# First norm's shift taken out of the transposed input and put into the projection biases; values of two groups projected first

**Profile.** How to read it: one execution, slowest core, us unless ns; L and a number is a source line. 1 busy time by engine, 2 the same in 40 slices (tenths; PEclk the granted TensorE clock), 3 DMA queues, 4 the chain that set the end, 5 groups by cost and what they waited for, 6 DMA issues and landing times.

```text
span 1067.7 us, 17173 instructions; the slowest of 8 cores (1054.1 to 1067.7 us)
## 1 busy us (share of the span) xinstructions
PE 970.5 (91%) x6032; PEld 484.6 (45%) x6032; DVE 474.5 (44%) x854; ACT 399.0 (37%) x648; POOL 212.2 (20%) x166
## 2 busy tenths in 40 slices
PE   2269998799978879999999999999999999999998
PEld 1124444455545644444444544444444444444443
DVE  1136746566556652222225663434343434343433
ACT  3156886566746652222226751111111111111110
POOL 3004224000100013443324453010601070000000
PEclk9979999989989689999999999999999999999999
DMA  9996826658695583110109973050403130000113
GB/s 185 179 165 120 188 72 100 119 112 176 121 158 149 153 143 63 40 40 20 40 1 238 295 142 115 1 79 2 158 1 55 25 119 1 1 1 20 68 71 158
DMA packets 61347, 103.90 MB, mean 97 GB/s; under 512 B 4304, under 2 KB 40272, under 8 KB 61264
## 3 DMA queue, kind: packets, MB, share of 16 engines
q0 software_dynamic: 31856, 32.25, 22.6%
q1 hardware_dynamic: 29408, 70.56, 20.6%
HBM read 122.45 MB, written 12.58 MB: 126 GB/s over the span
## 4 chain that ended last, share of the span: by engine, by line
PE 79%; DMA 8%; ACT 5%; DVE 3%; issue 3%; POOL 0%; another core or an unknown queue 0%; SPq 0%; DVEq 0%; ACTq 0%; POOLq 0%
PE ps_all L661 21%; PE ps_all L645 21%; PE ps_all L550 11%; DMA arena<-x 4%; PE ps_all L509 4%; PE ps_all L429 4%; PE ps_all L623 4%; DMA arena<-w_ada 3%; PE ps_all L595 3%; PE ps_all L592 3%; ACT arena L743 2%; PE ps_all L433 2%; PE ps_all L470 2%; PE ps_all L571 1%; PE ps_all L534 1%
## 5 line engine op out<-in xcount | busy, mean ns | idle before, releaser
L645 PE MATMUL ps_all<-arena 128*128 128x512 bf16 x1024 | 223.6, 379 | 0.0
L661 PE MATMUL ps_all<-arena 128*128 128x512 bf16 x1024 | 223.5, 379 | 0.0
L813 ACT ACTIVATE arena<-ps_all 128x512 f32<-128x512 f32 x128 | 76.4, 598 | 336.0 <-PE ps_all L645 334.3
L661 PEld LDWEIGHTS ps_all<-arena 128*128 128x128 bf16 x1024 | 100.4, 98 | 120.7
L645 PEld LDWEIGHTS ps_all<-arena 128*128 128x128 bf16 x1024 | 100.0, 98 | 120.5
L1059 DVE SCALAR_TENSOR_TENSOR arena<-ps_all,arena 128x512 bf16<-128x512 f32 x128 | 88.4, 691 | 140.0 <-ACT arena L813 140.0
L1075 DVE TENSOR_TENSOR arena<-ps_all,arena 128x512 f32<-128x512 f32 x128 | 88.5, 691 | 121.4 <-PE ps_all L661 121.4
L550 PE MATMUL ps_all<-arena 128*128 128x512 bf16 x512 | 118.1, 384 | 0.0
L1159 POOL TENSOR_TENSOR arena<-arena 128x1024 bf16<-128x1024 f32 x32 | 75.3, 2362 | 115.7 <-PE ps_all L661 73.4
L743 ACT ACTIVATE arena<-ps_all 128x1280 bf16<-128x1280 f32 (+1 forms) x64 | 77.5, 1211 | 52.7 <-PE ps_all L470 47.0
L429 PE MATMUL ps_all<-arena 128*128 128x512 bf16 (+1 forms) x288 | 69.7, 388 | 17.0 <-DMA arena<-w_in 14.0
(11 more groups left out here) (110 smaller groups left out, 1002.3 us busy)
## 6 DMA issues: line engine op xcount, KB each, us to landing
arena<-x SPq DMA_DIRECT2D x50, 512.0 KB, 7.5
arena<-w SPq DMA_DIRECT2D x32, 512.0 KB, 3.6
arena<-w_ada POOLq DMA_DIRECT2D x12, 1024.0 KB, 13.7
arena<-w POOLq DMA_DIRECT2D x32, 256.0 KB, 10.0
out<-arena SPq DMA_DIRECT2D x16, 512.0 KB, 2.6
arena<-w_in POOLq DMA_DIRECT2D x14, 512.0 KB, 27.4
scr_rows<-arena SPq DMA_DIRECT2D x32, 128.0 KB, 3.4
arena<-scr_rows SPq DMA_DIRECT2D x16, 256.0 KB, 2.8
```

What stands on the lines that cost most here:

```text
L645: ins = e.matmul(bank(n % 4), lhsT=W1q[qt % 2][:, kc, fc * 128:(fc + 1) * 128], rhs=h2T[:, kc, tb * 512:(tb + 1) * 512], start=(kc == 0), ...
L661: ins = e.matmul(bank(4 + n % 4), lhsT=aTq[i % 2][:, fc, tl * 128:(tl + 1) * 128], rhs=W2q[qt % 2][:, fc, hc], start=(fc == 0), stop=(fc = ...
L813: e.activation(out=sqf[n % 2], in_=bank(n % 4), func=AF.Square).then_inc(s_sqf)
```

**Starting point.**

| what | value |
|---|---|
| time, median of 3 runs | 1067.27 us (1066.24 to 1068.77) |
| the profiled execution | 1069.31 us |
| its span on the slowest core | 1067.7 us |
| spans of the 8 cores | 1054.1 to 1067.7 us |
| granted TensorE clock, by core | 0.971 to 0.982 |
| TensorE matmul busy | 970.5 us (91%) |
| VectorE busy | 474.5 us (44%) |
| ScalarE busy | 399.0 us (37%) |
| chain that ended last: TensorE / DMA / ScalarE / VectorE | 79% / 8% / 5% / 3% |
| of it: `arena<-x` and `arena<-w_ada` | 4% and 3% |
| loads of `w_ada`: 12, each 1024 KB in SBUF, landing | 13.7 us median |

**Reference program.**

```python
mod = jax.nn.silu(c) @ w_ada[l] + b_ada[l]
shift1, scale1, gate1, shift2, scale2, gate2 = [m[:, None, :] for m in jnp.split(mod, N_MOD, axis=-1)]
h = _rmsnorm(x, norm1_w[l]) * (1.0 + scale1) + shift1
z = h @ w_in[l] + b_in[l]
q, k, v, u, g_a, g_b = jnp.split(z, split_pts, axis=-1)
q = _rmsnorm(q.reshape(b, s, N_NA_HEADS, HEAD_DIM), q_norm_w[l])
k = _rmsnorm(k.reshape(b, s, N_NA_HEADS, HEAD_DIM), k_norm_w[l])
...
y_na = _neighbourhood_attention(q, k, v, rpb[l]) @ w_na_out[l]
y_fn = _fourier_mix(u) @ w_fn_out[l] + b_fn_out[l]
merged = jax.nn.sigmoid(g_a) * y_na + jax.nn.sigmoid(g_b) * y_fn
x = x + gate1 * (merged @ w_o[l])
...
```

**Patch.** The evictions of transposed x only scale. `hT_own` therefore holds the first norm's output without its shift. A new kind of step, `s`, computes the shift (`s0`, from the two `w_ada` blocks) and its products with the query weight (`s1`) and with the key and value weights (`s2`), 64, 32 and 64 matmuls of one column each, which are added to the biases in `bin_pp`. After the last projection of a group, VectorE adds the shift to that group of `hT_own` in place (step `A`), since later stages read it. The loads are put in another order, and so are the steps: the values of groups 0 and 1, then queries and keys of both. The evictions of query projections of group 0 wait for `s1`. The combined Fourier weight (`w` and `b` steps) moves from group 1 to group 2.

```diff
-    groups = [["q0", "q1", "q2", "k0", "q3", "k1", "v0", "k2", "v1", "k3", "v2", "v3"],
-              [kind + str(idx) for kind, idx in fold], [kind + str(idx) for kind, idx in qkv], last]
-    order = [(g, name) for g, names in enumerate(groups) for name in names]
+    order = [(g, f"v{i}") for g in (0, 1) for i in range(4)] + [(0, f"q{i}") for i in range(4)]
+    order += [(0, "s0"), (0, "s1")] + [(1, f"q{i}") for i in range(4)] + [(0, "s2")]
+    order += [(g, f"k{i}") for g in (0, 1) for i in range(4)]
+    order += [(2, name) for name in ["v0", "v1", "q0", "w0", "k0", "w1", "v2", "w2", "q1", "w3", "k1", "w4", "v3", "w5",
+                                     "q2", "w6", "k2", "w7", "b0", "q3", "k3"]]
+    order += [(3, name) for name in ["q0", "k0", "v0", "q1", "k1", "v1", "q2", "k2", "m0", "q3", "k3", "v2", "v3", "K0",
+                                     "K1", "V0", "K2", "K3", "m1", "V1"]]
...
-        put(base[2] - 3 + 3 * h, "E", h)
+        put(base[2] + 4 + 4 * h, "E", h)
...
-        if p - LAG in pend:
-            steps.append(("Q", pend.pop(p - LAG)))
+        for i in ((p - LAG,) if p - LAG not in held else ()) if p < s1 else (held[:2] if p == s1 else (p - s1 - 1 + held[2], p - LAG)):
+            if i in pend and (i not in held or i - held[0] <= p - s1 + 1):
+                steps.append(("Q", pend.pop(i)))
...
-        wada_buf = [V((14 + i * 8) * KB, [128, 8, 512], BF16) for i in range(4)]
+        wada_buf = [V(o * KB, [128, 8, 512], BF16) for o in (46, 54, 14, 22)]
...
-            for nb in range(4):
+            for nb in (2, 3):
                 e.wait_ge(s_wa[nb], 16)
...
+                    elif kind == "s":
+                        if idx == 0:
+                            tiles = [(wada_buf[nb], cb) for nb in (0, 1) for cb in range(4)]
+                            for nb in (0, 1):
+                                e.wait_ge(s_wa[nb], 16)
+                        else:
+                            tiles = [(Wqkv[n], cb) for n in ((0,), (1, 2))[idx - 1] for cb in range(4)]
+                            e.wait_ge(s_sh, 1)
+                            if idx == 2:
+                                e.wait_ge(s_win["k"], 32)
+                        for c, (w, cb) in enumerate(tiles):
+                            for kc in range(8):
+                                ins = e.matmul(out[:, c:c + 1], lhsT=w[:, kc, cb * 128:(cb + 1) * 128],
+                                               rhs=scb[:, kc:kc + 1] if idx == 0 else sh1b[:, kc:kc + 1], start=(kc == 0),
+                                               stop=(kc == 7))
...
+                    if p == FIRST[s[2]]:
+                        e.wait_ge(s_bq, 1 if s[2] == "q" else 2)
...
+                elif s[0] == "A":
+                    g = s[1]
+                    e.wait_ge(s_pj, LASTP[g] + 1)
+                    for kc in range(8):
+                        hs = hT_own[:, kc, g * 512:(g + 1) * 512]
+                        ins = e.tensor_scalar(out=hs, in0=hs, scalar1=sh1[:, kc:kc + 1], scalar2=None, op0=ALU.add)
+                    ins.then_inc(s_fix)
...
-                                              scalar1=gs1[:, kc:kc + 1], scalar2=sh1[:, kc:kc + 1], op0=ALU.mult,
-                                              op1=ALU.add)
+                                              scalar1=gs1[:, kc:kc + 1], scalar2=None, op0=ALU.mult)
...
+            wada_in(2)
+            wada_in(3)
+            halves_in(2, "v")
             for i in range(2):
                 e.dma_start(out=Wqkv[0][:, :, 256 * i:256 * i + 256],
                             in_=win_v[:, :, 256 * i:256 * i + 256]).then_inc(s_win["qr"[i]], 16)
-            for i, kind in ((1, "k"), (2, "v")):
-                for hf in range(2):
-                    ks = slice(4 * hf, 4 * hf + 4)
-                    e.dma_start(out=Wqkv[i][:, ks, :], in_=win_v[:, ks, i * 512:(i + 1) * 512]).then_inc(s_win[kind], 16)
+            wada_in(0)
+            wada_in(1)
+            halves_in(1, "k")
+            for hf in range(2):
+                gs = slice(2 * hf, 2 * hf + 2)
+                e.dma_start(out=wuT[:, gs, :], in_=wuT_v[:, gs, :]).then_inc(s_win["w"], 16)
...
-                    elif p in (16, 20):
+                    if p in (24, 28):
                         e.wait_ge(s_pj, p)
...
             for n in range(18):
                 if n == 4:
                     e.wait_ge(s_wa[3], 16)
+                if n == 8:
+                    e.wait_ge(s_wa[1], 16)
                 x_in(n)
```

More of the change, by code:

```diff
@@ L47, in put @@
         inject.setdefault(i, []).append(what)
-    cost = {"w": 0.2, "b": 0.2, "K": 0.5, "V": 0.5}
+    cost = {"w": 0.2, "b": 0.2, "K": 0.5, "V": 0.5, "s": 0.5}
     at = [0]
@@ L59, in phase_a_steps @@
     halo = next(i for i, (_, name) in enumerate(order) if name == "K0")
-    due = [(q, at[base[q // 2]] - 2 - 5 * (1 - q % 2)) for q in range(2, 8)] + [(8, at[halo] - 2), (9, at[-1] - 2), (10, at[-1] + 3)]
+    due = [(4, at[base[2]] - 4.5), (5, at[base[2]] - 1)]
+    due += [(q, at[base[q // 2]] - 2 - 5 * (1 - q % 2)) for q in range(6, 8)] + [(8, at[halo] - 2), (9, at[-1] - 2), (10, at[-1] + 3)]
     for q, t in due:
@@ L69, in phase_a_steps @@
     for h in range(8):
-        put(base[2] - 3 + 3 * h, "E", h)
+        put(base[2] + 4 + 4 * h, "E", h)
+    for q in (2, 3):
+        put(q - 1, "S", 2 * q)
+        put(q - 1, "S", 2 * q + 1)
+        put(q - 1, "L", q)
+        put(q - 1, "D", q)
+        put(q + 1, "B", q, 0)
+        put(q + 1, "B", q, 1)
+    for g in range(4):
+        put(min(max(i for i, (o, name) in enumerate(order) if o == g and name[0] in "qkv") + 4, len(order) + 1), "A", g)
+    held = [i for i, x in enumerate(order) if x[0] == 0 and x[1][0] == "q"]
+    s1 = order.index((0, "s1"))
     steps = [("B", 0, 0), ("B", 0, 1), ("B", 1, 0), ("B", 1, 1)]
@@ L164, in build_program @@
     NK = len(KJ)
-    EVP = {s[1]: n + 1 for n, s in enumerate(s for s in PROJ if s[5] < 0)}
+    EVP = {s[1]: n + 1 for n, s in enumerate(s for s in PROJ if s[5] < 0 and s[2] != "s")}
     FIRST = {kind: min(s[1] for s in PROJ if s[2] == kind) for kind in "qkvwbm"}
+    LASTP = [max(s[1] for s in PROJ if s[2] in "qkv" and s[4] == g) for g in range(4)]
     PM = [s[1] for s in PROJ if s[2] == "m"]
@@ L247, in build_program @@
         bu_bf = V(2576, [128, 4], BF16)
+        sh1b = V(2944, [128, 8], BF16)
         n1w32 = V(2592, [128, 8], F32)
@@ L327, in build_program @@
         s_sq, s_bn, s_ln, s_rs, s_qk, s_kw = sem("qk_sq"), sem("qk_sum"), sem("qk_ln"), sem("qk_rstd"), sem("qk_normed"), sem("k_weighted")
+        s_sh, s_bq, s_fix = sem("shift_ready"), sem("biases_shifted"), sem("hT_shifted")
         s_twb, s_bt, s_bte, s_wa2, s_m2 = sem("twb_in"), [sem(f"btab_in{i}") for i in range(8)], sem("btab_exp"), sem("wada2_in"), sem("mod2_ready")
@@ L415, in pe_program @@
                         old = PROJ[p - 6]
-                        if old[5] >= 0:
+                        if old[2] == "s":
+                            if old[3] == 0:
+                                e.wait_ge(s_sh, 1)
+                            else:
+                                e.wait_ge(s_bq, old[3])
+                        elif old[5] >= 0:
                             e.wait_ge(s_qk, old[5] + 1)
@@ L503, in fill @@
                     if part == 0:
+                        if h == 0 and t == 0 and M == 0:
+                            e.wait_ge(s_fix, 4)
                         if h == 1 and t == 0:
@@ L703, in act_program @@
                     ins = e.activation(out=hT_own[:, kc, q * 256:(q + 1) * 256],
-                                       in_=bank_bf(2 * q + 1)[:, (kc - 4) * 256:(kc - 3) * 256], func=AF.Identity,
-                                       scale=gs1[:, kc:kc + 1], bias=sh1[:, kc:kc + 1])
+                                       in_=bank_bf(2 * q + 1)[:, (kc - 4) * 256:(kc - 3) * 256], func=AF.Copy,
+                                       scale=gs1[:, kc:kc + 1])
             ins.then_inc(s_tpa)
@@ L843, in dve_program @@
             e.wait_ge(s_mod, 1)
-            e.tensor_tensor(out=ppx[:, 0:16], in0=bank(7)[:, 0:16], in1=bada_pp[:, 0:16], op=ALU.add).then_inc(s_vk)
+            e.tensor_tensor(out=ppx[:, 8:16], in0=bank(7)[:, 8:16], in1=bada_pp[:, 8:16], op=ALU.add).then_inc(s_vk)
             own += 1
@@ L890, in dve_program @@
                                       in_=bank(k).rearrange("p (a b) -> p a b", a=8)).then_inc(s_pe_ev)
+                    elif kind == "s":
+                        if idx == 0:
+                            e.tensor_tensor(out=sh1, in0=bank(k)[:, 0:8], in1=bada_pp[:, 0:8], op=ALU.add).then_inc(s_vk)
+                            own += 1
+                            e.wait_ge(s_vk, own)
+                            e.tensor_copy(out=sh1b, in_=sh1).then_inc(s_sh)
+                            e.wait_ge(s_sh, 1)
+                        else:
+                            bs = bin_pp[:, 0:4] if idx == 1 else bin_pp[:, 4:12]
```

(15 more changed lines are left out.)

**Forecast.** Loads were taken to bound the projection stage's first 80 us, TensorE the rest. A 10 to 14 us gain, against 3 us of matmuls and perhaps 3 us of norms, gave about 11.5 us less: 1055.8 us, between 1049 and 1066.

**After the run.** Slower: a run takes 0.91% more time than it did.

The changed kernel took 1078.57 us (median of 5, from 1077.47), the kernel before, run beside it, 1067.39 us. The ratio of the two is 1.0091, with a 95% interval of 1.0071 to 1.0111: slower by 7.6 to 11.9 us, where 11.5 us less had been forecast. Executions in which one die ran at a clearly lower clock, one of these five among them, are left out of all ratios and of the medians in the table of experiments; of one experiment (the old last group alone) that leaves a single execution.

What follows compares the result with a forecast made beforehand.

Steps and rivals of the forecast that it cites:

- The step that failed: Projection stage after 80 us: bound by TensorE, busy 19.3 of 20 us, so work done earlier is not waited for later.
- The early start: Projection stage before 80 us: values start near 38 us, twelve projections fill to about 62 us; 10 to 14 us won.
- The shift's blocks: Loads of the shift's modulation weight in the projection stage: forecast to come near 65 to 70 us.
- The way to the other side: Projection stage: shift's blocks land after 80 us, held queries block six banks, sixteen norms follow; near 1072 us; slower 0.10.
- The run of norms behind the shift: ScalarE, projection stage: sixteen query and key norms, some 2 us each, may hold back the group behind by 3 us.
- The in-place additions: VectorE, projection stage: four additions of the shift fit into its gaps; no cost in us was given.
- The one-column matmuls: TensorE, projection stage: 96 more matmuls net for the shift, at 31 ns each, cost 3 us.

Runs made afterwards that it cites:

- the old last group alone: Changed kernel with only the last group's order and the places of the bias table's exponentials and loads as before; its one execution took 1074.86 us.

**Why the prediction was wrong.**

**What made the kernel slower.** The loss is 9.7 us by the ratio 1.0091, and it is complete when the projection stage ends. Three costs of handling the shift late and of the new order account for it. The largest: the norms of group 0's queries are held until the shift's product is in the query biases, so that ScalarE starts its norms at 77.6 us, some 9 us after the first query is projected (without the hold it started them at 67.5 us). With those norms alone not held (the shift's product left out of the query biases) the ratio was 1.0044, 5.0 us less. The second: VectorE's four in-place additions of the shift, of 2.3 to 3.2 us each; without them the ratio was 1.0065, 2.8 us less, and without the hold and the additions it was 1.0022. The third: the new order of the last group and the later exponentials of the attention bias table, which end with attention waiting 4.89 us for the halo keys, where it had waited 1.96 us; with these put back as well, the ratio was 1.0009, with attention starting at 180.5 us as before (180.4). So the three together are shown to hold the loss, and the early start is shown to have paid nothing even without them. How much each holds by itself is known only to some 2 or 3 us.

**The step that failed** is the first one: that the stage behind the loads is bound by TensorE (busy 19.3 us of 20), so that projections done earlier are not waited for later. It took norms for a side cost of one run of sixteen, and not for what paces the stage. Each query or key projection, 36 in all, needs about 2.0 us of ScalarE (a square of 0.69, a logarithm of 0.69, an exponential of 0.63 us). With one of the three passes left out of each norm the kernel before ran at 0.9928 of its time, 7.7 us less, although TensorE was busy 93.9 us of 100 from 80 to 180 us: ScalarE's norms set the pace along with TensorE. ScalarE itself was busy 77.8 us of these 100; whether the sum of its work counts, or the length of each norm's chain through the six banks, was not separated. The change brought forward values, which need no norm, and put the norms back: when it had the first query of group 0 normed, at 82.5 us, the kernel before had had six queries and keys through that step. TensorE did 4.8 us more from 40 to 80 us and 7.8 us less in the 80 us behind it.

**The early start.** Values were forecast to start near 38 us; they started at 36.2. That twelve projections would then fill the time to 62 us was wrong by 12 us: they were through at 73.9, since x tiles 4 to 7 came in after the value weights (TensorE idled 6.15, 1.53 and 1.38 us around their transposes), and much of the work ran at the lower clock (24 matmuls in 7.64 us, where 32 took 7.07 us at 67 us). Instead of 33 us of useful TensorE work by 80 us against 23, there were 31.8 busy us from 36.2 us on (28.1 of them from 40 us on) against 23.3, some of them at the lower clock; 12 projections were begun by then against 9. So there was a gain ahead of 80 us; it was lost behind.

**The shift's blocks** came in time: when the twelve projections were done, at 67.5 to 73.9 us over the cores, their products started without a wait on every core, so the loads were not what held the norms. The way to the other side that the prediction described, near 1072 us, needed these blocks to land after 80 us. They did not, and the rest of it came all the same: the next query projection waited until 83.36 us for the bank of a held query, and the norms followed in a row.

**The run of norms behind the shift** was seen, and priced at 3 us. The hold alone was worth 5.0 us, and the sixteen norms in a row used up what the values had gained: in the changed kernel TensorE needed 40 us for twelve query and key projections from 78 to 118 us.

**The in-place additions** were said to fit into VectorE's gaps. From 120 to 140 us VectorE was busy 17.7 us of 20, and the last addition, 2.30 us, stood right ahead of the halo keys' evictions. Leaving them out gave 2.8 us.

**The one-column matmuls** were priced at 3 us net. The new ones took 4.4 us, and those for the shift that they replaced had run in time in which TensorE waited for loads, so their going saved nothing.

**Not foreseen** was the last group: with one value projection less behind the halo keys, their chain of norm, eviction and GpSimd's weighting is no longer covered. With the old order and the old places of the table's exponentials alone, attention started 4.7 us earlier; how much of that belongs to the order and how much to the table's exponentials was not separated.

**What stays open.** With one ScalarE pass left out of every norm in both kernels they differ by 8.5 us, with an interval too wide to tell 6 from 9, although attention starts only 5.8 us apart; where the rest of that comes from was not settled. The kernel with all three costs undone was not run with fewer passes, nor with the combined Fourier weight back in group 1; so that its lead is eaten by ScalarE's chain is read from its waits, not shown by a run.

**What to carry to other kernels.**

Work that is moved earlier must be counted on every engine that it passes: bringing forward the projections that need no norm leaves those that need ScalarE for later, and the stage ends when the slower chain ends. An engine that is busy 19 us of 20 is not proof that it sets the pace; a run that shortens the other engine's work says more. A term taken out of an early operand comes back as other work (here additions, small matmuls and a hold), and it costs most where it stands in front of a stage's last evictions.

**What the runs showed of the hardware.**

TensorE's granted clock fell during the hold. In the changed kernel it was 1.00 from 66 to 78 us and 0.50 from 79 to 88 us: from 77.2 to 83.4 us TensorE was busy only 1.2 us of 6.2, with single matmuls between its waits. Eight matmuls of 512 columns took 3.57 us at 83.36 us, at the granted clock of 0.50, and 1.89 us at 90.07 us, at 1.00: the two levels of 1.2 and 2.4 GHz. The lower clock is not a cost of the hold alone. With the query norms not held, the clock of the slowest core was 0.50 from 78 to 84 us as well, behind the shift's one-column matmuls and waits of 1.47 and 1.05 us, and 23 matmuls of 512 columns took 7.70 us there.

Eight in-place additions took 2.30 us at 185.65 us, where GpSimd's passes overlapped them by 0.3 us, 2.52 us at 117.75 us (0.8 us) and 3.22 us at 126.38 us, when GpSimd worked beside most of them (DMA issues until 127.2, then a pass of 1.71 us where others took 1.56). VectorE's scaling of x took 1.92 us instead of 1.41 beside GpSimd's work, too. The Trainium skill, page "SBUF — State Buffer", section "SBUF: two separate sides", calls the port pair that the two engines share "an exclusive lock, not a bandwidth split". That the two slow each other agrees with a shared pair; that one shuts the other out is not borne out here, since VectorE began three of the eight additions between 127.5 and 128.4 us, within GpSimd's pass from 127.22 to 128.93 us. Spans of GpSimd's instructions are rough in these profiles, and no run here isolates the effect.
